# A hybrid mixer and ConvFFN layer on eight cores: modulation weights as the moving operand, a gain vector turned on TensorE, and mix banks read ahead of the norm's scale

**Trace summary.** One profiled execution on the slowest core, in us unless ns is written; L12 is line 12 of the kernel. 1 busy time (PEld: TensorE's weight loads), 2 busy tenths in 40 slices (PEclk: granted clock), 3 DMA queues, 4 the chain that ended last, 5 costly groups with the idle time before them and its releaser, 6 DMA issues.

```text
span 1474.7 us, 18375 instructions; the slowest of 8 cores (1453.7 to 1474.7 us)
## 1 busy us (share of the span) xinstructions
PE 1284.2 (87%) x6224; PEld 660.0 (45%) x6224; DVE 1058.8 (72%) x821; ACT 623.2 (42%) x811; POOL 192.7 (13%) x336
## 2 busy tenths in 40 slices
PE   6969999998879887799887886799779999986797
PEld 6946666543324333244433443345334444432343
DVE  1249974635867888844344899999998999999522
ACT  1262122249968998522435555333332333332010
POOL 1011301200000010100112343211011111100000
PEclk9988877999989999899998998999999999999899
DMA  9915743332563234692333446677373434341032
GB/s 265 302 42 125 172 121 101 79 86 42 95 56 89 77 88 108 135 244 70 95 129 121 87 114 125 97 128 144 42 86 41 100 72 99 72 100 22 24 105 86
DMA packets 60827, 154.26 MB, mean 105 GB/s; under 512 B 8512, under 2 KB 9920, under 8 KB 58688
## 3 DMA queue, kind: packets, MB, share of 16 engines
q0 software_dynamic: 27680, 49.82, 24.3%
q1 hardware_dynamic: 33056, 103.27, 22.0%
HBM read 169.30 MB, written 33.56 MB: 138 GB/s over the span
## 4 chain that ended last, share of the span: by engine, by line
PE 61%; issue 16%; DVE 10%; ACT 8%; DMA 3%; POOL 0%; DVEq 0%; SPq 0%; ACTq 0%; POOLq 0%
PE psum L386 14%; PE psum L655 11%; PE psum L412 8%; PE psum L632 6%; PE psum L647 6%; DVE arena L1181 6%; PE psum L614 3%; PE psum L604 2%; PE psum L507 2%; PE psum L538 2%; PE psum L518 2%; PE psum L527 2%; ACT arena L935 2%; DMA t1S<-arena 1%; PE psum L397 1%
## 5 line engine op out<-in xcount | busy, mean ns | idle before, releaser
L1181 DVE SCALAR_TENSOR_TENSOR arena<-arena 128x1024 f32<-128x1024 f32 x384 | 464.2, 1276 | 8.4 <-ACT arena L955 7.9
L386 PE MATMUL psum<-arena 128*128 128x512 bf16 x1024 | 249.0, 398 | 7.6 <-ACT arena L869 5.7
L632 PE MATMUL psum<-arena 128*128 128x512 bf16 x768 | 193.8, 410 | 56.3 <-ACT arena L946 53.7
L647 PE MATMUL psum<-arena 128*128 128x512 bf16 x768 | 179.3, 388 | 14.6 <-DVE arena L1193 14.5
L655 PE MATMUL psum<-arena 128*128 128x512 bf16 x768 | 168.5, 379 | 1.6 <-DVE arena L1193 1.6
L386 PEld LDWEIGHTS psum<-arena 128*128 128x128 bf16 x1024 | 103.6, 103 | 137.6 <-issue 35.4
L632 PEld LDWEIGHTS psum<-arena 128*128 128x128 bf16 x768 | 77.9, 104 | 164.8 <-issue 94.2
L412 PE MATMUL psum<-arena 128*128 128x2 f32 x768 | 133.2, 310 | 12.9 <-DMA arena<-wmod 12.9
L412 PEld LDWEIGHTS psum<-arena 128*128 128x128 f32 x768 | 134.4, 276 | 14.7 <-issue 12.9
L960 ACT ACTIVATE arena<-arena 128x1024 f32<-128x1024 f32 x48 | 50.8, 1058 | 181.9 <-DVE arena L1181 181.9
L955 ACT ACTIVATE arena<-arena 128x1024 f32<-128x1024 f32 x48 | 59.6, 1241 | 140.9 <-DVE arena L1193 140.7
(11 more groups left out here) (113 smaller groups left out, 1504.4 us busy)
## 6 DMA issues: line engine op xcount, KB each, us to landing
arena<-wup POOLq DMA_DIRECT2D x96, 256.0 KB, 5.2
arena<-xtok SPq DMA_DIRECT2D x32, 512.0 KB, 10.7
arena<-wmod SPq DMA_DIRECT2D x32, 512.0 KB, 7.4
arena<-win POOLq DMA_DIRECT2D x40, 256.0 KB, 5.4
arena<-wmod SPq DMA_DIRECT2D x8, 1024.0 KB, 14.3
gelS<-arena SPq DMA_DIRECT2D x8, 1024.0 KB, 8.1
arena<-gelS SPq DMA_DIRECT2D x8, 1024.0 KB, 5.3
t1S<-arena SPq DMA_DIRECT2D x32, 256.0 KB, 2.0
```

The source lines that it names most:

```text
L386: i = e.matmul(out, wt[:, k * 128:(k + 1) * 128], src[:, k, :], start=k == 0, stop=k == 7)
L632: m = e.matmul(rows(out, 128), wgb[u % 3][:, k * 128:(k + 1) * 128], hf4[:, t0 + 4 * p:t0 + 4 * p + 4, k, :], start=k == 0, stop=k == 7)
L647: m = e.matmul(rows(out, 128), wub[u % 3][:, k * 128:(k + 1) * 128], hf4[:, t0 + 4 * p:t0 + 4 * p + 4, k, :], start=k == 0, stop=k == 7)
L1181: e.scalar_tensor_tensor(out=acc3s[u % 3], in0=gp3s[u % 3][:, dy:dy + 16, dx:dx + 64], scalar=V("ffn_conv_w", t * 24 + j), in1=acc3s[u % 3 ...
```

**Starting point.**

| | us |
|---|---|
| median of the runs shown | 1474.25 (1471.0 to 1474.46) |
| the profiled execution itself | 1476.28 |
| its span on core 6, the slowest | 1474.7 |
| spans of the other cores | 1453.7 to 1471.7 |
| busy on core 6: TensorE / VectorE / ScalarE / GpSimd | 1284.2 / 1058.8 / 623.2 / 192.7 |

**Reference program.**

```python
def modulation(cond, w_mod, b_mod):
    m = jax.nn.silu(cond) @ w_mod + b_mod              # 1024 x 6144
    return jnp.split(m[..., None, :], 6, axis=-1)

sh1_x, sc1_x, ga1_x, sh2_x, sc2_x, ga2_x = modulation(c, w_mod, b_mod)
sh1_c, sc1_c, ... = modulation(c_ctx, w_mod, b_mod)
hc = rmsnorm(ctx, g_pre_mix) * (1.0 + sc1_c) + sh1_c
parts_c, hf_c, hb_c = project_and_scan(hc, p, zeros, zeros)
hx = rmsnorm(x, g_pre_mix) * (1.0 + sc1_x) + sh1_x
parts_x, hf_x, hb_x = project_and_scan(hx, p, hf_c[:, -1], hb_c[:, 0])
mix_x = finish_mixer(parts_x, hf_x, hb_x, rows, GRID_W, p)
x = x + ga1_x * rmsnorm(mix_x, g_post_mix)
fx = conv_ffn(rmsnorm(x, g_pre_ffn) * (1.0 + sc2_x) + sh2_x, rows, GRID_W, p)
x = x + ga2_x * rmsnorm(fx, g_post_ffn)
```

**Modification.**

*Modulation.* The host packs w_mod chunks 0 to 39 as 40 pieces of 128x1024 (ten groups of 512 outputs, four pieces each); the last eight chunks keep the old form (`wmodl`). A piece is two matmuls, `row_piece`: two stationary columns of `cond`, 512 moving columns of weights, summed over four pieces into a row pair 2x512. ScalarE copies the pair to SBUF (`row_in`), and TensorE turns it into columns by four small matmuls against the identity (`columns`); then the old copy (`mod_in`) follows. In the opening there are four groups, loaded in 16 transfers of 512 KB; in the pool stage six blocks where there were five, the turning one project block behind each. ScalarE empties three column tiles of each group and VectorE five, where it was four and four.

*Gain vectors.* GG1 and GG2 (128x8) are turned on TensorE to 8x128 (`turn_gain`), copied by ScalarE (`gain_in`) and written as 8 rows of 128. For GG1 this is in block 2 of the scan stage.

*Mixes.* `resid1` and `resid2` are cut in two: `gain1`/`gain2` multiply the banks by GGb and free them, waiting for the square alone; the norm's scale comes with the addition of x. The ten mixes stand at other merges, the turns three merges behind them instead of four, tile 9 is turned ahead of the FFN, and SP loads t1S tiles three merges earlier.

```diff
@@ tables
-        MB = [range(16, 21), range(21, 26), range(26, 31), range(31, 36), range(36, 40)]
-        MIXAT = {0: 0, 2: 1, 3: 2, 5: 3, 6: 4, 8: 5, 9: 6, 11: 7, 12: 8, 14: 9}
-        TRAT = {m + 4: i for m, i in MIXAT.items() if m < 12}
+        NCH = range(4, 10)
+        MIXAT = {0: 0, 1: 1, 3: 2, 4: 3, 6: 4, 7: 5, 9: 6, 10: 7, 11: 8, 13: 9}
+        TRAT = {m + 3: i for m, i in MIXAT.items() if m < 13}
@@ def pe
+            def row_piece(i, w, out):
+                for k in R2:
+                    m = e.matmul(out[0:2, 0:512], cond[:, 4 * (i % 4) + 2 * k:4 * (i % 4) + 2 * k + 2], w[:, 512 * k:512 * k + 512],
+                                 start=i % 4 + k == 0, stop=i % 4 + k == 4)
+                done(m, ("piece", i))
+            def columns(q, row, out):
+                e.wait_ge(*s_row[q])
+                for j in R4:
+                    m = e.matmul(out[:, 2 * j:2 * j + 2], row[0:2, 128 * j:128 * j + 128], ident[0:2, 0:2], start=True, stop=True)
+                done(m, ("cols", q))
@@ opening
-            out = hold(s_der["bc"], 7)
-            for q in N8:
-                e.wait_ge(*d_wm[q % 4][q])
-                for j in R2:
-                    modulate(2 * q + j, wmb[q % 4][:, 1024 * j:1024 * j + 1024], out[:, 4 * q + 2 * j:4 * q + 2 * j + 2])
+            cols = hold(s_der["bc"], 6)
+            for q in R4:
+                out = hold(s_row[q], 4 + q % 2)
+                for i in range(4 * q, 4 * q + 4):
+                    e.wait_ge(*d_wm[i % 8][i])
+                    row_piece(i, wmb[i % 8], out)
+                if q:
+                    columns(q - 1, modrow[:, 512 * q - 512:512 * q], cols[:, 8 * q - 8:8 * q])
+            columns(3, modrow[:, 1536:2048], cols[:, 24:32])
@@ scan stage
+                if n == 2:
+                    e.wait_ge(*s_der["GG1"])
+                    turn_gain(0, GG1, 6)
                 if n < 7:
                     conv(n + 1)
@@ behind the last merge
-            tr(8)
+            tr(9)
             e.wait_ge(*s_hf[8, 7])
             fg(0)
...
-                if u == 0:
-                    tr(9)
@@ def act
+            def row_in(q):
+                e.wait_ge(pe_done, full["piece", 4 * q + 3])
...
+                e.activation(out=dst[0:2], in_=ps[b][0:2, 0:512], func=AF.Identity).then_inc(*s_row.tick(q))
+            row_in(0)
+            row_in(1)
             normed(0)
+            row_in(2)
+            row_in(3)
             normed(1)
@@ def dve
-            def resid1(i):
-                e.wait_ge(*s_rs1[i, 1])
+            def gain1(i):
+                e.wait_ge(*s_sq1[i])
...
+                e.tensor_tensor(out=yn[i % 3], in0=psum[:, 6 * 512:8 * 512], in1=GGb, op=ALU.mult).then_inc(*s_y.tick(i))
+
+            def resid1(i):
+                e.wait_ge(*s_rs1[i, 1])
                 e.wait_ge(*d_xt[i % 3][i])
                 e.wait_ge(*s_y[i])
-                e.tensor_tensor(out=xt[i % 3], in0=yn[i % 3], in1=xt[i % 3], op=ALU.add).then_inc(*s_x1.tick(i))
+                e.scalar_tensor_tensor(out=xt[i % 3], in0=yn[i % 3], scalar=rs[:, i:i + 1], in1=xt[i % 3],
+                                       op0=ALU.mult, op1=ALU.add).then_inc(*s_x1.tick(i))
@@ def sp
-                    e.wait_ge(*s_der["GG1"])
-                    e.dma_start(out=ggS[0].rearrange("(c p) -> p c", p=128), in_=GG1, allow_slow_non_contiguous=True).then_inc(*d_ggS.tick(0))
+                if n == 2:
+                    e.wait_ge(*s_gt[0])
+                    e.dma_start(out=ggS[0].rearrange("(c p) -> c p", p=128), in_=gt[0:8]).then_inc(*d_ggS.tick(0))
...
-                load_t1(16 + m)
+                if 19 + m < 32:
+                    load_t1(19 + m)
```

222 lines of the change are left out of this document (136 added, 86 removed).

**Outcome.** Change in run time: -4.1%.

| | before | after |
|---|---|---|
| median of the runs, us | 1474.36 (4 runs, 1471.0 to 1475.22) | 1412.78 (4 runs, 1411.55 to 1414.17) |
| ratio after / before | | 0.9587, 95% interval 0.9569 to 0.9604 |
| profiled execution, us | 1476.3 | 1413.19 |
| span of the slowest core, us | 1474.7 (core 6) | 1411.7 (core 3) |
| spans of the eight cores, us | 1453.7 to 1474.7 | 1405.8 to 1411.7 |

What follows compares the result with a forecast made beforehand. Read stage by stage on the slowest core, TensorE's work and waits between engines and loads bound the kernel. Terms -12 - 26.8 - 12 - 22.5 - 3.7 - 2.2 = -79.2 gave 1397.1 profiled, 1395 us median; range 1376 to 1424.

Steps and rivals of the forecast that it cites:

- (a): New modulation instruction: 0.427 us each, bounds 0.216 and 0.853, with the clock staying up.
- Rivals 1 and 4: 1 (0.08): two stationary columns lose the clock, 1444 us; 4 (0.03): moving float32 rows of 512 read slowly, slower than before.
- Rival 2: Old modulation blocks are slow by their own waits, not the clock; pool stage +5 us, time 1427 us; chance 0.03.
- The rule weighed: Skill's rule that sustained busy matmul work holds full clock; prediction said the trace's two-moving-column blocks, falling to 0.50, disagree.
- (b): Opening: earlier A1 and second x tiles, period per group about 12 us instead of 12.8; -12 us, bounds 0 and -14.
- (c): Pool stage: TensorE's work 160.8 us against 187.6, so -26.8 us; bounds -47 and +14.
- (d): Scan stage: gain vector turned on TensorE removes the slow convolution interval's 13.6 us excess; -12 us, bounds 0 and -13.6.
- (e): Mix stage: banks free earlier, first up-projection starts at 106.2 us instead of 128.7; -22.5 us, bounds -31 and -5.
- Rival 3: Mix stage keeps a wait: hidden rows or a late x tile lengthen five merge groups 2.4 us each; 1407 us, chance 0.11.
- (f): Into the FFN: tr(9) moved away and VectorE's wait ahead of L1165 shrinks; -3.7 us, bounds 0 and -5.
- (g): Tail: last product, and the same at v = 14, starts behind the square instead of rstd; -2.2 us, bounds 0 and -2.5.

Runs made afterwards that it cites:

- wide_old: no_mod with 128 moving columns, 126 of them filler, in each modulation matmul instead of two; 1407.04 us, ratio 0.9555 to the kernel before.
- no_mod: Changed kernel with modulation taken back to the old form, weights stationary and two condition columns moving; 1446.9 us, ratio 0.9781 to the kernel before.
- ident_late: Changed kernel with TensorE's wait for the identity moved from ahead of the first weight piece to ahead of the first turning instructions; 1415.36 us.
- no_split: Changed kernel with ScalarE and VectorE sharing the hidden rows 4 to 4 as before, instead of 3 to 5; 1413.2 us.
- hid_first: Changed kernel with VectorE's hidden rows of a group ahead of its scalings of the next group in the opening; 1403.63 us.
- parity: Changed kernel with the last pool mix moved back to the half of the banks it had before; ratio 0.9556 to the kernel before.
- no_gain: Changed kernel with both gain vectors written as columns again, 4 bytes an element, without turning on TensorE; 1424.9 us.
- old_empty: Changed kernel with one product behind rstd again in the mixes only, also back at its old place in VectorE's list; 1441.23 us.
- fg0_first: Changed kernel with the first up-projection ahead of tile 9's transposes, their halves in two banks, and ScalarE's hidden(9) behind the first gate and tap; 1406.66 us.
- no_mix: Changed kernel with the mix stage and last products as before: one product behind rstd, old mix places, no t1S load lead, tr(9) in FFN; 1442.03 us.

**Why the prediction was right or wrong.**

**The direction, the place and the time** are inside the forecast and its range (1376 to 1424), 17.8 us above the likeliest value.

**(a) Price and clock: right.** 0.427 us an instruction, the value taken, and clock 1.00 behind it. Rivals 1 and 4 fall with the same two rows. Rival 2 (old blocks slow by their own waits) had the pool stage 5 us longer, where it is 24.7 shorter, and is refuted by wide_old as well: the same blocks with more moving columns lose their price. What the forecast could not know is that this fact makes the rearrangement of the weights unnecessary.

**The rule weighed.** In no_mod PE is busy 193.9 of 194.8 us of the pool stage and the clock averages 0.84; in wide_old it is busy 164.8 of 165.7, and the clock is 1.00. The Trainium skill (TensorE: Matmul & The Clock Gate, Part 1) has the chip set the clock by how busy TensorE has been recently, with sustained matmul work at the full level. By the profile's busy time both streams are sustained work; the runs agree with the rule only for the one whose matmuls move many columns.

**(b) Opening: -7.1 for -12, the larger misses.** A1 is made at 54.7 us for a forecast 53.5, and something else is last, as forecast. That it came so near is in part luck: TensorE began at 20.45 us and not at 9, a wait that the forecast had overlooked, and then had no pause up to 54.3. Two steps behind it failed. First, "the second group of x tiles lands at 51.3": its squares start at 54.5 on core 3 and from 51.3 to 54.8 on the eight cores, and with them the third group's squares come at 67.3 and not at 64.0; that is 3.3 of the 4.9 us. I first blamed the identity's wait; ident_late takes it away and gains nothing. What holds the squares then is a tile on some cores and the last row copy, which had no term, on others. Second, "each engine has its own share to empty, and the period becomes about 12": the other 1.6 us; the period is 12.8 with either share (no_split) and 9.3 to 9.8 once VectorE's order is turned round (hid_first). It was never a share of work. ScalarE's squares of group g+2 wait for its hidden rows of g, those for a bank that VectorE's hidden rows of g must empty, and these stand behind scalings of g+1 that wait for the sums just made.

**(c) Pool stage: -24.7 for -26.8, right.** VectorE's blocks did not stall PE. Up to the first projection of the scan stage the forecast had 160.8 us; it is 162.9, all of it busy. The pieces take 42.2 us for 41.0 and the turning instructions 6.3 for 4.8, and the 1 us allowed for small waits was not needed.

**(d) Gain vector: -6.1 for -12.** "Convolutions 33 to 36 us apart throughout" held on core 3 but for the first interval (37.3); on the other cores the third is 36.4 to 37.2 too. The stall of 13.6 went, as forecast. The step that failed is the price of what came instead: the turn, sized at 1.5 us and found at about 2, and a cost that had no term, 2 us in the first interval from the bank halves that a sixth modulation block turned round (parity). Core 3 has 245.4 where the median core has 243.3; that rest is open. The Trainium skill (DMA: Bandwidth & Descriptors, Specifications) asks for transfers of at least 512 bytes for full rate; the written rows are of just that length, and with 4-byte elements (written one block earlier) the stall returns (no_gain).

**From the last convolution to the first mix: +2.5 for 0.** In the medians of the cores it is +0.8 us (115.0, now 115.8). No run isolates it, and it stays open.

**(e) Mix stage: -18.9 for -22.5.** The mechanism is right in the part that was tried: with the old product at its old place in VectorE's list none of the gain is left (old_empty). The first up-projection starts 109.8 us behind the merge ahead of the first mix and not 106.2, along the path that was forecast. The last merge ends at 99.7 and not at 97.8, for PE waits 1.9 us at the transposes behind three mixes in a row, where I had no wait; scaled(9) ends at 105.8 and not at 105; and the transposes of tile 9 take 3.7 us and not 1.2, of which 1.75 lie between their halves, which share one bank, a thing that I had not read. That last term is the one mis-sized most, and moving it away gave 6 us (fg0_first). Rival 3 put 12 us more into this stage, and 3.6 were found; no tanh and no x tile held PE up. That its total of 1407 lies nearer to the measured time than 1395 does is luck.

**(f) and (g): -4.3 and -4.4 for -3.7 and -2.2.** The mechanism is right and (g) too small; no_mix shows both terms with the split taken back (318.5 and 356.0 us, as before). I counted the last tile and the one at v = 14. The tail is 1.0 us shorter (8.0, now 7.0), as counted. The other 3.4 us lie ahead of PE's end, where the first eight products stand between taps on VectorE and do not wait for rstd any more; VectorE's waits ahead of them fell only from 8.9 to 7.0 us, so this explains a part, and the rest is open.

**What to carry to other kernels.**

Ask of a matmul stream not only whether TensorE is busy, but how many columns move: where two move, padding them to 128 may cost nothing and give back the clock, before any weight is laid out anew. A period that repeats exactly and does not answer to shares of work is a loop of hand-overs; follow it once round and look for an in-order engine that does late work ahead of early work. When an edit adds one more user to alternating banks, recount who meets whom at the end of the alternation, and let a product that frees a bank wait for nothing that it can do without.

**What the runs showed of the hardware that I had not expected.**

- A float32 matmul instruction with 128 moving columns takes 0.114 us in a stream that changes its weights each time, one with two columns 0.107 at the high level and 0.200 at the low one that it brings about. The wide one is the cheaper by 19.2 us in 384.
- The piece instructions of 512 float32 columns hold clock 1.00 with only two stationary columns, so a narrow stationary side does no harm here.
- Once more the clock column reads 1.00 where the rows show the lower level: the four instructions of ident_late's first piece take 3.57 us, twice what four take later, in a window whose clock reads 1.00.
- Beside a write of 4 KB in elements of 4 bytes, 256 KB stores take 8.9 to 21.4 us to land (no_gain); near the write of the same vector as 8 rows of 512 bytes none takes more than 5.5.
